# Queue order and piecewise S5 kernels ahead of a mixture-of-experts layer; context rows in buffers of their own

### What is the reference?

```python
def _layer(x, mod, p, ctx):
    sh1, sc1, g1, sh2, sc2, g2 = jnp.split(mod, 6, axis=-1)   # mod = silu(c) @ w_ada + b_ada
    h = _rmsnorm(x, p['g_pre_mix']) * (1 + sc1) + sh1
    pa, pq, pk, pv, pc = jnp.split(h @ p['w_in'], IN_SPLITS, axis=-1)
    ya = _chunk_mlp(pa, p['sgu_g'], p['w_sp'], p['b_sp'])
    ...
    yb = _nat_attn(q, k, v, ck, cv, p['rpb'])          # context: _ctx_attn
    yc, _ = _s5(pc, p, lax.complex(s_re, s_im))        # bidirectional state space, 16 groups
    ...
    mixed = jnp.concatenate([ya, yb, yc], axis=-1) @ p['w_out']
    x = x + g1 * _rmsnorm(mixed, p['g_post_mix'])
    h = _rmsnorm(x, p['g_pre_ffn']) * (1 + sc2) + sh2
    x = x + g2 * _rmsnorm(_moe(h, p), p['g_post_ffn'])  # top 8 of 64 experts, and a shared one
```

### Which lines change?

In `project`, the eight `skew` rereads are issued behind modulation chunks 7 to 9 and `w_in` chunk 3; modulation chunk 10 is asked for ahead of the first `matD` store, and chunk 11 ahead of the wait for the S5 kernels and of their 15 `lagD` stores. On TensorE the 32 transposes go in four parts of eight and the 16 groups in four pieces, between modulation chunks and products. In `route` the context tile's three rows go to buffers of their own (`dn[3]` and `dn[0]`, which expert weights fill later), by SyncE right behind the token loads; two expert `down` loads move behind the last tile.

```diff
--- before.py
+++ after.py
@@ -248,27 +248,27 @@
         load("ada", 5)
         load("ada", 6)
         load("in", 2)
-        sp.wait_ge(skew_out, 16 * QC)
-        for r in range(GR):
-
-            sp.dma_start(k.skew[r * QC:(r + 1) * QC, :, :],
-                         k.skewD[:, :, GR - 1 - r:2 * GR - 1 - r, :].rearrange("c h r j -> c h (r j)")).then_inc(k.skew_in, 16)
         load("ada", 7)
         load("ada", 8)
         load("ada", 9)
         load("in", 3)
+        sp.wait_ge(skew_out, 16 * QC)
+        for r in range(GR):
+
+            sp.dma_start(k.skew[r * QC:(r + 1) * QC, :, :],
+                         k.skewD[:, :, GR - 1 - r:2 * GR - 1 - r, :].rearrange("c h r j -> c h (r j)")).then_inc(k.skew_in, 16)
 
         def store(m):
             sp.dma_start(k.matD[m], B if m == 0 else A[:, :]).then_inc(mat_out, 16)
+        load("ada", 10)
         sp.wait_ge(XT_taken, GD // 4)
         store(0)
-        load("ada", 10)
+        load("ada", 11)
         sp.wait_ge(K_taken, 1)
         for s in range(Q):
             sp.dma_start(k.lagD[:, :, Q - 1 - s, :], kB[s * CH:(s + 1) * CH, :, :]).then_inc(lag_out, 16)
         for s in range(Q - 1):
             sp.dma_start(k.lagD[:, :, 2 * Q - 2 - s, :], kF[s * CH:(s + 1) * CH, :, :]).then_inc(lag_out, 16)
-        load("ada", 11)
         for m in (1, 2):
             sp.wait_ge(mats, m)
             store(m)
@@ -739,29 +739,34 @@
                 ada(5)
         mod(5)
 
-        def s5_kernels():
-
-            pe.wait_ge(X_ready, 1)
-            for n in range(GD // 4):
+        def s5_turned(part):
+            if part == 0:
+                pe.wait_ge(X_ready, 1)
+            for n in (2 * part, 2 * part + 1):
                 if n >= 2:
                     pe.wait_ge(XT_taken, n - 1)
                 for g in range(4):
                     last = pe.transpose(bank[3 + n % 2][:, g * P:(g + 1) * P], A[:, (4 * n + g) * P:(4 * n + g + 1) * P],
                                         ident[:, :])
                 last.then_inc(XT_t, 1)
-            pe.wait_ge(XT_taken, GD // 4)
-            for g in range(G):
+
+        def s5_kernels(g0):
+            if g0 == 0:
+                pe.wait_ge(XT_taken, GD // 4)
+            for g in range(g0, g0 + G // 4):
                 col = slice(g * CH, (g + 1) * CH)
                 pe.matmul(bank[5][:, col], lhsT=A[:, g * P:(g + 1) * P], rhs=C1[:, g, :], start=True, stop=True)
                 b = G + g
                 pe.matmul(bank[6][:, col], lhsT=A[:, b * P:(b + 1) * P], rhs=C1[:, b, :], start=True, stop=True)
                 last = pe.matmul(bank[3][0:CH, col], lhsT=A[:, g * P + (Q - 1) * CH:(g + 1) * P], rhs=C1[:, g, :],
                                  start=True, stop=True)
-            last.then_inc(K_ready, 1)
-
-        def columns(what, w, js):
+            if g0 + G // 4 == G:
+                last.then_inc(K_ready, 1)
+
+        def columns(what, w, js, parts=range(2)):
             for j in js:
-                for part, (lo, n) in enumerate(((0, LAT), (LAT, CTX))):
+                for part in parts:
+                    lo, n = ((0, LAT), (LAT, CTX))[part]
                     out = begin(what, (j, part))
                     for kk in range(KD):
                         last = pe.matmul(out[:, 0:n], lhsT=w[:, kk, j * P:(j + 1) * P], rhs=hT[:, kk, lo:lo + n],
@@ -783,15 +788,23 @@
         ada(7)
         columns("q", w, [2])
         mod(7)
+        s5_turned(0)
         ada(8)
+        s5_turned(1)
         columns("q", w, [3])
         mod(8)
+        s5_turned(2)
         ada(9)
-        s5_kernels()
+        s5_turned(3)
         w = weights("in", 2)
-        columns("k", w, [0])
+        columns("k", w, [0], [0])
+        s5_kernels(0)
+        s5_kernels(4)
+        columns("k", w, [0], [1])
+        s5_kernels(8)
         mod(9)
         ada(10)
+        s5_kernels(12)
         columns("k", w, [1])
         mod(10)
         ada(11)
@@ -1301,6 +1314,8 @@
     sb = k.scoped(scope)
     gate_b, scale_b = k.gates
     shift_b = sb("shift2_b", [P, D])
+    lat_rows = (gate_b[:, :], shift_b[:, :], scale_b[:, :])
+    ctx_rows = (k.dn[3][:, 0:D], k.dn[3][:, D:2 * D], k.dn[0][:, 0:D])
     tmp = sb("tmp", [P, D])
     h2 = [sb(f"h2_{i}", [P, D]) for i in range(2)]
     ss, ssum, rms, rstd = (sb(n, [P, NT, 2]) for n in ("ss2", "ssum2", "rms2", "rstd2"))
@@ -1359,6 +1374,8 @@
             sp.dma_start(tile[:, :], k.modD[1, g].partition_broadcast(P)).then_inc(b_in, 16)
         for t in range(NT):
             sp.dma_start(k.x1[:, t, :], x_src[t]).then_inc(x_in, 16)
+        for tile, g in zip(ctx_rows, (2, 3, 4)):
+            sp.dma_start(tile, k.modD[0, g].partition_broadcast(P)).then_inc(ctx_b, 16)
         sp.dma_start(wr[:, :, :], a["w_router"][0].rearrange("(p k) e -> p k e", k=KD)).then_inc(wr_in, 16)
         sp.dma_start(br[:, :], a["b_router"][0].partition_broadcast(P)).then_inc(wr_in, 16)
         sp.dma_start(ring[2][:, 0:KD * F], a["w_s_gate"][0].rearrange("(p k) f -> p (k f)", k=KD)).then_inc(ws_in, 16)
@@ -1368,8 +1385,10 @@
         load_down(sp, k, a, 1, 1)
         sp.wait_ge(mix_ready, NT)
         load_gu(sp, k, a, 0, 0)
+        load_gu(sp, k, a, 2, 2)
+
+        sp.wait_ge(h2_ready, NT)
         load_down(sp, k, a, 0, 0)
-        load_gu(sp, k, a, 2, 2)
         load_down(sp, k, a, 2, 2)
 
     @block.gpsimd
@@ -1414,10 +1433,6 @@
         iota(k.ids[:, :, 3], [[2 * TOPK * P, NT]], -OFF, 0)
         iota(k.ids[:, :, 4], [[0, NT]], 0, 2 * TOPK).then_inc(iotas, 1)
         for t in range(NT):
-            if t == CTX_T:
-                pool.wait_ge(h2_ready, CTX_T)
-                for tile, g in ((gate_b, 2), (shift_b, 3), (scale_b, 4)):
-                    pool.dma_start(tile[:, :], k.modD[0, g].partition_broadcast(P)).then_inc(ctx_b, 16)
             pool.wait_ge(h2_ready, t + 1)
             pool.dma_start(h2_rows[t * P:(t + 1) * P, :], h2[t % 2][:, :]).then_inc(h2_sent[t % 2], 16)
         pl(pool.memset(fresh[:, :, :], 1.0))
@@ -1472,6 +1487,7 @@
         for t in range(NT):
             if t == CTX_T:
                 dve.wait_ge(ctx_b, 48)
+            gate_r, shift_r, scale_r = ctx_rows if t == CTX_T else lat_rows
             x = k.x1[:, t, :]
             dve.wait_ge(mix_sq, 2 * t + 2)
             tt(ssum[:, t, 0:1], ss[:, t, 0:1], ss[:, t, 1:2], ALU.add).then_inc(mix_sum, 1)
@@ -1479,7 +1495,7 @@
             v(dve.reciprocal(rstd[:, t, 0:1], rms[:, t, 0:1]))
             for h in range(2):
                 half = slice(h * 512, (h + 1) * 512)
-                last = stt(tmp[:, half], bank[2 * (t % 2) + h][:, :], rstd[:, t, 0:1], gate_b[:, half], ALU.mult, ALU.mult)
+                last = stt(tmp[:, half], bank[2 * (t % 2) + h][:, :], rstd[:, t, 0:1], gate_r[:, half], ALU.mult, ALU.mult)
             v(last)
             tt(x, x, tmp[:, :], ALU.add).then_inc(x1_ready, 1)
             dve.wait_ge(x1_rms, t + 1)
@@ -1489,8 +1505,8 @@
                 dve.wait_ge(h2_t, t - 1)
             spread = h2[t % 2][:, :].rearrange("p (k q) -> p q k", k=KD)
             v(stt(spread, x.rearrange("p (q k) -> p q k", k=KD), rstd[:, t, 1:2],
-                  scale_b[:, :].rearrange("p (q k) -> p q k", k=KD), ALU.mult, ALU.mult))
-            tt(spread, spread, shift_b[:, :].rearrange("p (q k) -> p q k", k=KD), ALU.add).then_inc(h2_ready, 1)
+                  scale_r.rearrange("p (q k) -> p q k", k=KD), ALU.mult, ALU.mult))
+            tt(spread, spread, shift_r.rearrange("p (q k) -> p q k", k=KD), ALU.add).then_inc(h2_ready, 1)
 
         def hidden(t):
             dve.wait_ge(silu_ready, t + 1)
```

More of the change, by code:

```diff
@@ L250, in _ @@
         load("in", 2)
+        load("ada", 7)
+        load("ada", 8)
+        load("ada", 9)
+        load("in", 3)
         sp.wait_ge(skew_out, 16 * QC)
```

### Where does the old version spend its time?

One profiled execution on the slowest core, in us unless ns is written; L12 is line 12 of the kernel. 1 busy time (PEld: TensorE's weight loads), 2 busy tenths in 40 slices (PEclk: granted clock), 3 DMA queues, 4 the chain that ended last, 5 costly groups with the idle time before them and its releaser, 6 DMA issues. The chain is left out here.

```text
span 1406.0 us, 27016 instructions
## 1 busy us (share of the span) xinstructions
PE 1298.2 (92%) x8994; PEld 738.9 (53%) x8994; DVE 566.6 (40%) x1726; ACT 339.1 (24%) x675; POOL 320.8 (23%) x390
## 2 busy tenths in 40 slices
PE   4998999978989869899999999999999999999766
PEld 3543644856754434555555555555555555555322
DVE  1272367377814344233333333333333333333168
ACT  4121011165122211222222222222222222222111
POOL 4021140040010000233232333333332323233101
PEclk9799799989999969999999999999999999999878
DMA  9856533471254330744696798989998998673195
GB/s 355 254 149 194 187 124 127 158 211 69 88 215 172 130 140 1 303 168 153 264 400 239 287 406 324 417 317 419 364 418 339 412 404 351 253 285 126 54 431 226
DMA packets 90153, 349.10 MB, mean 248 GB/s; under 512 B 22661, under 2 KB 27924, under 8 KB 62592
## 3 DMA queue, kind: packets, MB, share of 16 engines
q1 hardware_dynamic: 68208, 300.31, 55.7%
q0 software_dynamic: 21040, 46.67, 9.1%
q10 hardware_dynamic: 864, 1.57, 0.3%
HBM read 484.32 MB, written 46.87 MB: 378 GB/s over the span
## 5 line engine op out<-in xcount | busy, mean ns | idle before, releaser
L1956 PE MATMUL banks<-rings,hT 128*64 128x256 f32 x3712 | 420.0, 379 | 1.9 <-ACT hT L1846 1.2
L1956 PEld LDWEIGHTS banks<-rings,hT 128*64 128x64 f32 x3712 | 261.4, 137 | 189.4 <-issue 67.9
L1980 PE MATMUL banks<-downs,hT 128*64 128x512 f32 x928 | 223.2, 602 | 0.9 <-issue 0.9
L1819 POOL DMA_INDIRECT h<-h2D,toks x117 | 118.2, 1010 | 455.3 <-DVE kept L1883 435.0
L1846 ACT ACTIVATE hT<-banks 128x512 f32<-128x512 f32 x116 | 69.3, 597 | 378.0 <-PE banks L1943 377.9
L1832 POOL DMA_INDIRECT yD<-hT,dest x116 | 118.1, 1018 | 132.7 <-ACT hT L1860 130.2
L1916 DVE COPY hT<-banks 128x128 f32<-128x128 f32 x116 | 33.8, 292 | 255.1 <-PE banks L1967 255.1
L1860 ACT ACTIVATE hT<-banks,gain 128x512 f32<-128x512 f32 x116 | 79.7, 687 | 180.5 <-PE banks L1980 180.5
L1980 PEld LDWEIGHTS banks<-downs,hT 128*64 128x64 f32 x928 | 56.2, 138 | 68.7 <-issue 68.7
L1873 DVE COPY info<-wparts 128x20 bf16 x118 | 21.2, 180 | 153.8 <-issue 152.7
L1943 PE MATMUL banks<-ident,h 128*128 128x128 f32 x464 | 76.1, 287 | 0.0
(11 more groups left out here) (453 smaller groups left out, 1477.7 us busy)
## 6 DMA issues: line engine op xcount, KB each, us to landing
rings<-w_e_gate SPq DMA_DIRECT2D x116, 1024.0 KB
rings<-w_e_up SPq DMA_DIRECT2D x116, 1024.0 KB
downs<-w_e_down SPq DMA_DIRECT2D x116, 1024.0 KB
rings<-w_ada SPq DMA_DIRECT2D x12, 2048.0 KB, 11.3
rings<-yD SPq DMA_DIRECT2D x8, 2048.0 KB, 17.3
rings<-w_in SPq DMA_DIRECT2D x4, 2048.0 KB, 12.4
rings<-matD SPq DMA_DIRECT2D x3, 2048.0 KB, 14.3
matD<-rings SPq DMA_DIRECT2D x2, 2048.0 KB
```

The lines of the kernel that those rows point to most:

```text
L1819: pool.indirect_dma_start(out=xg[u], out_offset=None, in_=k.h2D, bounds_check=2 * TOK - 1, oob_is_err=False, in_offset=bass.IndirectOffset ...
L1956: last = pe.matmul(bank[par][h * SB:(h + 1) * SB, 0:F], lhsT=lhsT, rhs=w[:, (h * KD + kk) * F:(h * KD + kk + 1) * F], start=(kk == 0), sto ...
L1980: last = pe.matmul(bank[4 + par][h * SB:(h + 1) * SB, :], lhsT=hidT[par][:, kk, :], rhs=down[:, kk * D + h * 512:kk * D + (h + 1) * 512], ...
```

### What were the times without the change?

| what | value |
|---|---|
| time, median of 3 runs | 1416.13 us (1404.22 to 1416.46) |
| profiled execution, its own time | 1407.8 us |
| its span | 1406.0 us |
| TensorE (PE) busy, whole span | 1298.2 us (92%) |
| VectorE (DVE) busy | 566.6 us (40%) |
| mean granted TensorE clock | 0.955 |
| PE busy, granted clock, 100 to 140 us | 35.64 of 40 us, 0.91 |
| PE busy, granted clock, 160 to 180 us | 20.00 of 20 us, 0.74 |
| PE busy, granted clock, 480 to 520 us | 21.10 of 40 us, 0.66 |
| 32 matmuls of 512 columns at line 767, from 133.31 us | 8.92 us |
| 16 matmuls of a modulation chunk at line 677, from 191.12 us | 1.92 us |

### Did it help?

Run time went down by 1.4%.

The changed kernel took 1391.87 us (median of 4 runs, 1387.20 to 1397.02), against 1415.38 us of the kernel before in the same comparison (4 runs, 1404.22 to 1416.46). The ratio of the comparison is 0.9864, with a 95% interval of 0.9823 to 0.9904: 14 to 25 us less. The four runs came in two pairs, 1387.20 and 1387.34 us, and 1396.40 and 1397.02 us; the profiled execution is the one of 1387.34 us.

A forecast was written before the change was run, and what follows sets the result against it. TensorE was taken to bound the stretch up to about 278 us. The terms, 6 + 8.8 - 3.5 + 8.4 = 19.7 us, of which 19 counted from the 1416.1 us median, gave 1397 us, range 1384 to 1408.

The forecast's parts named there:

- The wait at modulation chunk 7: In `project`: with rereads moved back, nearly all the 4.36 us wait and most slow clock after go; about 6 us less.
- The new wait at chunk 10: In `project`: rereads and w_in chunk 3 now stand ahead of this load, so TensorE waits 3 to 4 us.
- The S5 kernels in pieces: In `project`: pieces take 15.6 us against 23.0 us, 7.4 us less, plus 1.4 us on the product behind: 8.8 us.
- The context tile: In `route`: with rows already there VectorE starts 8.4 us sooner, counted in full because TensorE was waiting for it.
- The clock after the gap: In `route`: TensorE's gap stays near 8 us, so the slow clock after it was left as it is.

### Why was the prediction right, and which of its terms was off?

The prediction gave 1397 us (1384 to 1408) from a sum of four terms, 19.7 us in all; measured were 1391.87 us and, between the two profiled executions, 20.6 us.

**The main cause.** TensorE bounds the kernel (busy 93% of the changed kernel's span), and the change took waiting away from it at two places of about equal weight. The new order of SyncE's queue takes 7.9 us from the stretch of `project`, from the product behind modulation chunk 6 to the gate matmuls (172.0 us before, 164.1 us with that order alone). The change in `route` (the context tile's rows loaded early, two expert loads behind the tile) takes 8.3 us from TensorE's gap at that tile (16.55 us before, 8.23 us with that change alone). By whole times the first alone took 1401.62 us against 1412.23 us (ratio 0.9933, 0.9909 to 0.9957), the second alone 1405.07 us against 1412.23 us (ratio 0.9931, 0.9907 to 0.9955). These two ratios multiply to 0.986, and the whole change measured 0.9864; but the kernel with both parts and without the third took 1398.54 us against 1411.10 us, ratio 0.9906 (0.9873 to 0.9939). So whole times alone don't settle what the third part, the S5 kernels in pieces, is worth: the timelines give it 2 us (below).

**The wait at modulation chunk 7, foretold at 6 us: right in kind, 7.2 us measured.** The weights of the chunk stood behind eight rereads in one queue. With the rereads behind, the wait of 4.36 us went, the chunk ran in full clock, and the work behind the next product began at 122.89 us instead of 130.65 us, of which 0.5 us had been there already: 7.2 us. The Trainium skill says of one queue of a DMA engine that descriptors start in order, though pipelined ("DMA: Bandwidth & Descriptors", section "Two DMAs through the same engine are not ordered"). The traces fit that, in that the chunk was asked for at 103.17 us before and at 102.66 us changed, and the wait went with the rereads ahead of it; no run parts the order in the queue from the share of the engines that the rereads took.

**The new wait at chunk 10, foretold at 3 to 4 us: right in kind, the waiting about half as long.** TensorE waited 2.00 us for it, and ran it in 3.64 us instead of 1.92 us, 3.7 us together; but the prediction had counted waiting only. With the rereads moved behind chunk 11 the wait went and the stretch became 2.7 us shorter, while the chunk's matmuls stayed slow (13 of them took 3.97 us). So the wait cost about 2.7 us, and the slow clock on the chunk came without it, too.

**The S5 kernels in pieces, foretold at 8.8 us: the step that failed.** The prediction took the work in pieces at full clock (7.4 us less than the block) and the product behind at full clock too (1.4 us less). The count of the work was right: a group of three products went at 0.69 us and eight transposes at 1.09 us, which makes 15.4 us for all in place of the block's 23.0 us. What failed was that the pieces would keep the clock up. The granted clock was 0.81 from 150 to 155 us and 0.84 from 155 to 160 us, with TensorE busy for 5.00 of each 5 us; the context part of the product took 3.38 us instead of 1.89 us, and the product behind the last piece 10.62 us instead of 8.92 us, where it had taken 10.29 us behind the block. So the 1.4 us on that product did not come, and 1.5 us of loss on the context part came on top.

What the pieces were worth is read between two products that every kernel has, from the work behind the product after chunk 7 to the product after chunk 11. With the queue and the rows changed and the block kept it took 61.7 us (123.67 to 185.39), in the changed kernel 59.7 us (122.89 to 182.59), so pieces and new wait together gave 2.0 us, where 5.3 us were forecast. With the rereads behind chunk 11, so without the new wait, it took 57.0 us (123.92 to 180.95): free of the wait the pieces were worth 4.7 us, not 8.8 us. In the kernel with the pieces and, of the queue's changes, only the early chunk 11, where the product behind the last piece ran in 8.92 us, it took 55.0 us (129.62 to 184.57): 6.8 us. Before any change it took 62.3 us, 0.56 us of it a wait at chunk 11 that the queue's order takes away by itself. The Trainium skill describes a clock gate with the two levels 1.2 and 2.4 GHz that follows how busy TensorE has been, and tells of falls through gaps in which it waits for DMA ("TensorE: Matmul & The Clock Gate", sections "What's actually happening" and "HAM oscillation — how this bites in real kernels"). The trace agrees on the levels (0.50 and 1.00), but in the changed kernel the clock fell with no gap recorded in TensorE's work, during matmuls of 16 columns.

**The context tile, foretold at 8.4 us: right.** VectorE had stood idle for 15.58 us while three rows were broadcast from DRAM; with the rows in buffers of their own TensorE's gap there went from 16.55 to 8.28 us. The clock after the gap stayed low, as was said: the turns of the tile took 1.97 us in both.

**The small terms, which the sum didn't have.** 0.5 us came ahead of the first changed place. 1.1 us came between the context tile and the first routed expert, where the 32 matmuls behind the tile's router product took 15.29 instead of 16.32 us; they took 14.94 to 15.44 us in all four kernels with the early rows and 15.97 to 16.44 us in the four without, so this goes with the shorter gap. Behind the first routed expert it was 0.7 us.

**That the sum met the profiles so closely is partly luck.** The pieces with their wait gave 3.3 us less than forecast. Chunk 7 gave 1.2 us more, and the wait at chunk 11 (0.6 us) and the small terms (2.3 us) were not in the sum; together they make up for it, 19.7 us foretold and 20.6 us found.

**What the sum didn't have: the parts need each other.** With the pieces alone the kernel was slower, 1419.41 us against 1412.23 us (ratio 1.0053, 1.0028 to 1.0078). The kernels come out later in TensorE's order, the last modulation chunk was asked for only behind them and behind the issues of 15 stores, and TensorE waited 10.26 us for it. With that one load asked for ahead of the stores the same kernel took 1402.08 us against 1411.10 us (ratio 0.9954, 0.9924 to 0.9985), and the wait was gone. So the early request for the last chunk buys only 0.56 us with the block (the wait that stood there before) and is what makes the pieces possible.

**What stays open.** The times of one kernel spread by 10 us and more. The way between the gate matmuls and the context tile, which the change hardly touches (only the early row loads fall in it), took 210 to 220 us in the profiled executions, longer where the granted clock was lower (20 us of it at 0.91 in the kernel before and in the changed one, at 0.53 to 0.58 in four of the other six kernels). The two pairs of times of the changed kernel, 9 us apart, would fit a stage that is short in one pair and long in the other: the profile is of a run of the shorter pair and has this way at 210.2 us, while the kernel without the pieces ran four times in 1396.86 to 1398.93 us, and its profile has it at 218.6 us. This is not shown, as only one run of each left a trace. Whether the lower clock there comes by chance or is favoured by when the stage starts was not tried; it limits what the whole times can tell of a part worth 2 us. Nor is it settled why the product behind the last piece ran at full clock in one kernel and not in the changed one. The slow product does not need the wait at chunk 10: with the pieces alone TensorE's work is in the same order, there is no wait there, and that product took 10.62 us too.

### What carries over to other kernels?

Loads that the bounding engine waits for should stand in the queue ahead of bulk traffic whose consumer is far away; but moving the bulk back puts it ahead of something else, so work out the next load's deadline as well. When work of the bounding engine is reordered, every load that is asked for behind that work moves with it, and must be moved up in the queue first. Rows that one odd tile needs at the end cost a buffer when loaded early and a full DMA round (here 8.4 us) when they reuse the one in use.

### What did the runs show of the hardware that was not expected?

The clock of TensorE fell to half in stretches where the profile records it busy all the time. In the kernel with the pieces alone it was busy 5.00 of every 5 us from 130 to 185 us, and the granted clock was 1.00 up to 160 us, 0.64 in the next 5 us and 0.50 from 165 to 175 us; the small matmuls of 16 columns begin there at 157 us, and with them weight loads fill 4.80 of 5 us, where from 150 to 155 us, in long products, they took 2.22. What in them brings the clock down, the few columns or the weight load that each needs, no run tried. In the kernel before it was 0.50 from 155 to 170 us, also busy 5.00 of each 5 us, but short waits between the transposes (0.78 us the longest) had gone before. The 32 matmuls behind the block took 10.29 to 11.55 us in the kernels with it, against 8.92 us at full clock. Pieces of eight and four groups, with 16 latent matmuls ahead and 16 context matmuls between, did not prevent the fall; in the changed kernel the clock was back behind those 16 context matmuls, where groups went at 0.69 us again.

When it comes back is not the same from one execution to the next. Two kernels that had issued the same work up to 170 us (the pieces alone, and the pieces with chunk 11 asked for early, at 170 us) had a clock of 0.50 and of 0.95 from 165 to 170 us.

The eight rereads, 192 KB each, went with full DMA engines (share 1.13) at about 140 GB/s, where loads and a store of whole chunks moved 446 GB/s at a share of 1.08, and so cost other loads far more time than their bytes say.
